# Experts: turning the activations between the two products on VectorE instead of TensorE

**Profile.** The page is one execution under the profiler, slowest core; times in us unless marked ns, Lnnn a source line. Parts: engine busy times, 40 slices in busy tenths (PEclk is TensorE's granted clock), DMA queues, the critical chain, the costliest instruction groups (busy, mean ns, idle before and its releaser), DMA issues. The chain is left out here.

```text
span 2254.8 us, 54992 instructions
## 1 busy us (share of the span) xinstructions
PE 1974.8 (88%) x24283; PEld 1364.1 (60%) x24283; DVE 581.9 (26%) x1486; ACT 402.7 (18%) x1105; POOL 71.6 (3%) x130
## 2 busy tenths in 40 slices
PE   6978577776679999979897698999999999999974
PEld 4755355554557777756565596666866676666643
DVE  2013245454520000023235733211112111111103
ACT  2004233333311000011131321210111111011102
POOL 0000010110000000000000000000000000000001
PEclk9998789999889999989998759999999999999987
DMA  8319699999582323076432008498999889879894
GB/s 267 133 62 387 200 335 300 349 337 271 225 278 95 112 75 131 1 238 235 116 117 65 19 2 326 171 387 327 374 381 387 325 331 361 311 277 401 333 408 156
DMA packets 261145, 541.53 MB, mean 240 GB/s; under 512 B 27445, under 2 KB 70386, under 8 KB 260908
## 3 DMA queue, kind: packets, MB, share of 16 engines
q1 hardware_dynamic: 246086, 490.20, 61.3%
q0 software_dynamic: 13088, 45.49, 5.9%
q10 hardware_dynamic: 1734, 2.32, 0.4%
HBM read 523.22 MB, written 14.75 MB: 239 GB/s over the span
## 5 line engine op out<-in xcount | busy, mean ns | idle before, releaser
L2568 PE MATMUL PS<-moe_ring,moe_X 128*32 128x256 f32 (+1 forms) x5760 | 317.1, 368 | 25.1 <-DMA moe_ring<-in_moe_w 16.6
L2568 PEld LDWEIGHTS PS<-moe_ring,moe_X 128*32 128x32 f32 x5760 | 196.4, 111 | 129.6 <-issue 25.7
L2588 PE MATMUL PS<-moe_ring,moe_HT 128*32 128x256 f32 x4224 | 261.6, 380 | 4.1 <-issue 2.4
L1028 PE MATMUL PS<-H,ffn_ring 128*128 128x320 f32 x704 | 191.9, 436 | 3.5 <-ACT H L238 3.5
L2568 PE MATMUL PS<-moe_ring,H 128*32 128x256 f32 (+1 forms) x3456 | 184.4, 363 | 1.6 <-issue 1.6
L2588 PEld LDWEIGHTS PS<-moe_ring,moe_HT 128*32 128x32 f32 x4224 | 145.2, 110 | 65.9 <-issue 6.4
L1028 PEld LDWEIGHTS PS<-H,ffn_ring 128*128 128x128 f32 x704 | 134.9, 192 | 60.2 <-issue 5.1
L2723 ACT ACTIVATE moe_silu<-PS 128x128 f32<-128x128 f32 (+1 forms) x144 | 38.6, 268 | 662.0 <-PE PS L2568 662.0
L413 PE MATMUL PS<-H,w_ring 128*128 128x320 f32 x512 | 144.9, 446 | 10.8 <-DMA w_ring<-in_w_in_even 5.7
L2568 PEld LDWEIGHTS PS<-moe_ring,H 128*32 128x32 f32 x3456 | 112.2, 110 | 64.3 <-issue 4.0
L741 PE MATMUL PS<-ident,KV 128*128 128x128 f32 x832 | 119.2, 300 | 32.9 <-DMA KV<-in_cache_win_kv 21.9
(11 more groups left out here) (493 smaller groups left out, 1995.5 us busy)
## 6 DMA issues: line engine op xcount, KB each, us to landing
moe_ring<-in_moe_w SPq DMA_DIRECT2D x168, 1024.0 KB, 9.9
moe_ring<-in_moe_w SPq DMA_DIRECT2D x40, 2048.0 KB, 15.5
ada_ring<-in_ada_w SPq DMA_DIRECT2D x24, 2048.0 KB, 14.6
KV<-in_cache_win_kv SPq DMA_DIRECT2D x80, 512.0 KB, 18.7
KV<-in_cache_moba_kv SPq DMA_DIRECT2D x64, 512.0 KB, 14.8
KV<-in_cache_moba_kv POOLq DMA_DIRECT2D x64, 512.0 KB, 10.4
ffn_ring<-in_ffn_w SPq DMA_DIRECT2D x14, 2048.0 KB, 12.1
moe_ring<-in_moe_w SPq DMA_DIRECT2D x32, 512.0 KB, 7.8
```

The lines of the kernel that those rows point to most:

```text
L1028: mm = pe.matmul(PS[:, 2 * (f % 2) + w, 0:TOK], RING[:, (n + w) % R, k, m * P:(m + 1) * P], rhs[:, k, :], start=(k == 0), stop=(k == KT - 1))
L2568: mm = pe.matmul(PS[32 * j:32 * j + 32, i % 2, 0:2 * w].rearrange("p (a n) -> p a n", a=2), X[:, k, UNIT * u:UNIT * (u + 1)], RING[:, slot ...
L2588: mm = pe.matmul(PS[32 * g:32 * g + 32, 3, 0:256], HT[:, i % 2, 32 * j:32 * j + 32], rows[:, 256 * g:256 * (g + 1)], start=(j == 0), stop= ...
```

**Starting point.**

| what | value |
|---|---|
| time, median of 3 runs | 2257.59 us (2257.08 to 2263.29) |
| the profiled execution, its time and its span | 2256.41 us, 2254.8 us |
| TensorE / VectorE / ScalarE busy | 1974.8 (88%) / 581.9 (26%) / 402.7 (18%) us |
| turning products, line 2576 | 1152 instructions, 1442.1 to 2214.4 us, median 273 ns |
| the last weight transfer of the experts lands | 2207.8 us |
| expert weights moved | 168 x 1 MB, 40 x 2 MB, 32 x 0.5 MB, 277 MB in all |

**Task.**

```python
def swiglu(x, w1, w3, w2):
    return jnp.dot(jax.nn.silu(jnp.dot(x, w1)) * jnp.dot(x, w3), w2)
...
    # per expert block a: x_slots of its tokens, then the weighted sum per token
    y = lax.map(lambda a: swiglu(a[0], w1[a[1]], w3[a[1]], w2[a[1]]),
                (x_slots.reshape(n_blocks, MOE_BLOCK, shape[-1]), block_e))
    out = jax.ops.segment_sum(y.reshape(cap, shape[-1]).astype(F32) * slot_gate[:, None], slot_tok, num_segments=n + 1)[:n]
```

**Modification.** TensorE's turn and ScalarE's copy are taken out. VectorE transposes the product with an instruction that turns each block of 32 by 32 in its place, so hidden column 32 k + q of column group j ends on partition 32 j + q, in block k. The rows of the second weight are put on the partitions in the same order: its panel is loaded by four transfers, one for each 32 partitions, and the panel counts 64 on its semaphore instead of 16. The down product of a step now follows the up product of the next one directly. The loop of the late steps is changed in the same way.

```diff
         def load(self, sp, expert, c, kind, slot, semaphore):
...
             else:
-                src = weights("moe_w2")[512 * c:512 * c + width, :].rearrange("(k p) n -> p k n", p=P)
-                sp.dma_start(self.RING[:, slot, 0:width // P].rearrange("p k w n -> p k (w n)"), src).then_inc(semaphore, 16)
+                src = weights("moe_w2")[512 * c:512 * c + width, :].rearrange("(j k q) n -> j q k n", j=4, q=UNIT)
+                for j in range(4):
+                    own = self.RING[UNIT * j:UNIT * (j + 1), slot, 0:width // P].rearrange("p k w n -> p k (w n)")
+                    sp.dma_start(own, src[j]).then_inc(semaphore, 16)
...
-            return sum(32 if PANELS[m][1] < 2 else 16 for m in range(n % R, n + 1, R))
+            return sum(32 if PANELS[m][1] < 2 else 64 for m in range(n % R, n + 1, R))
...
                             pe.wait_ge(panel_in[n % R], landed(n))
                         else:
-                            share = 32 if kind < 2 else 16
+                            share = 32 if kind < 2 else 64
...
-                def turn(e, i):
-                    pe.wait_ge(hid_done, at(e, i + 1))
-                    ge(pe, ht_done, at(e, i))
-                    for j in range(4):
-                        mm = pe.matmul(PS[32 * j:32 * j + 32, 2, 0:P], HID[:, i % 2, 32 * j:32 * j + 32], ident[:], start=True, stop=True)
-                    mm.then_inc(turned, 1)
...
                 for i in range(N):
                     if i + 1 < N:
                         static_up(i + 1)
-                    turn(None, i)
-                    if i:
-                        down(None, i - 1, STEPS[i - 1])
+                    down(None, i, STEPS[i])
                     extras(i)
-                down(None, N - 1, STEPS[N - 1])
...
-                def turned_out(e, i, step):
-                    act.wait_ge(turned, at(e, i + 1))
-                    ge(act, down_done, at(e, i - 1))
-                    if width_of(step[3]) == P:
-                        act.activation(HT[:, i % 2, :], PS[:, 2, 0:P], ACT.Copy).then_inc(ht_done, 1)
...
                 def product(e, i, step):
                     w = width_of(step[3])
                     dve.wait_ge(silu_done, at(e, i + 1))
-                    ge(dve, turned, at(e, i - 1))
-                    if w == P:
-                        last = dve.tensor_tensor(HID[:, i % 2, :], SIL[:, i % 2, :], PS[:, i % 2, w:2 * w], ALU.mult)
...
-                    last.then_inc(hid_done, 1)
+                    dve.tensor_tensor(HID[:, i % 2, 0:w], SIL[:, i % 2, 0:w], PS[:, i % 2, w:2 * w], ALU.mult).then_inc(hid_done, 1)
+                    dve.wait_ge(hid_done, at(e, i + 1))
+                    ge(dve, down_done, at(e, i - 1))
+                    dve.transpose(HT[:, i % 2, 0:w], HID[:, i % 2, 0:w]).then_inc(ht_done, 1)
...
                     if i + 1 < N:
                         product(None, i + 1, STEPS[i + 1])
-                    if i:
-                        static_add(i - 1)
+                    static_add(i)
                     extras(i)
-                static_add(N - 1)
...
```

More of the change, by code:

```diff
@@ L2370, in moe_phase @@
         late_in = [sem(f"moe_late_in{i}") for i in range(LR)]
-        (order_set, up_done, silu_done, hid_done, turned, ht_done, down_done, y_done, sl_set, gathered, xe_out, items_set, chain_sem) = (
-            sem("moe_" + n) for n in ("order_set", "up_done", "silu_done", "hid_done", "turned", "ht_done", "down_done", "y_done",
+        (order_set, up_done, silu_done, hid_done, ht_done, down_done, y_done, sl_set, gathered, xe_out, items_set, chain_sem) = (
+            sem("moe_" + n) for n in ("order_set", "up_done", "silu_done", "hid_done", "ht_done", "down_done", "y_done",
                                       "sl_set", "gathered", "xe_out", "items_set", "chain"))
@@ L2710, in _ @@
                             up(e, i + 1, LATE_STEPS[i + 1], XA)
-                        turn(e, i)
-                        if i:
-                            down(e, i - 1, LATE_STEPS[i - 1])
-                    down(e, PER - 1, LATE_STEPS[PER - 1])
+                        down(e, i, LATE_STEPS[i])
                     gather_late(e + 2)
@@ L2791, in _ @@
                         silu(None, i + 1, STEPS[i + 1])
-                    turned_out(None, i, STEPS[i])
                     extras(i)
@@ L2800, in _ @@
                             silu(e, i + 1, LATE_STEPS[i + 1])
-                        turned_out(e, i, LATE_STEPS[i])
                     gathered_late(e + 2)
@@ L2964, in _ @@
                             product(e, i + 1, LATE_STEPS[i + 1])
[L2965 to L2971, removed]
+                        u = LATE_STEPS[i][4]
+                        if i == 0:
+                            dve.wait_ge(rows_written[NG - 2], 64 * len(GROUPS[NG - 2]))
+                            dve.wait_ge(late_written, e * 64 + 64)
+                        add(e, i, LATE_STEPS[i], 0, begun.get(u))
+                        begun[u] = i
                         if i == 4:
@@ L2974, in _ @@
                             one_hot(0, EXTRA, POSX[:, :, bass.ds(e + 1, 1)]).then_inc(late_sl, 1)
-                    add(e, PER - 1, LATE_STEPS[PER - 1], 0, begun[LATE_STEPS[PER - 1][4]])
                 dve.wait_ge(g2_out, 4)
```

**Effect.** New time over old: 1.1204, so slower.

The kernel after the change takes 2533.0 us in the median of four runs (2517.0 to 2542.9), against 2258.56 us for the kernel before. The ratio is 1.1204, with a 95% interval of 1.1144 to 1.1265: 274 us, or 12%, slower. The profiled execution has a span of 2515.5 us, 260.7 us more than that of before.

A forecast was written before the change was run, and what follows sets the result against it. TensorE was taken to set most of the experts' stage, weight transfers close behind. Half-rate loads cost 226 us, less 86 slack and about 22 overlap, the 29 saved hidden: 118 us more, 2375 us, range 2230 to 2425.

The forecast's parts named there:

- The rate: Second weight's loads, four transfers over 32 partitions each: about half the rate, costing its 88 MB 226 us more.
- two stores: Basis for half the rate: 512 KB from 128 partitions land in 2.6 us, 256 KB from 64 in 2.9 us.
- the price of the transfers: Ring refill in the experts' stage: second weight at half rate costs 226 us more, overlap takes about 22 us back.
- some overlap between the parts: Four partition parts of each second-weight load: some overlap between them takes about 22 us back.
- The slack: Ring refill, about 1450 to 2208 us: 262 MB at 390 GB/s need 672 of 758 us, leaving 86 us.
- The saved turn: TensorE's turning products in the experts' stage: at most 132 static steps times 0.22 us, 29 us, hidden behind the transfers.
- VectorE's transpose: Between the products in the experts' stage: covered by the next up product, 3.5 us long.
- The other side: Second weight's four parts overlap in the queue at full rate, saved products count: 2232 us; chance of faster 0.22.
- the sum by bytes: Transfers in the ring's refill: 226 us more for the second weight's 88 MB at half rate, about 22 us back.

**Why the prediction was right in its direction and too low in its size.**

**The main cause.** Each panel of the second weight is loaded by four transfers to 32 neighbouring partitions, and such transfers run at about half the rate of one over all 128. With these loads alone put into the kernel before, it took 2540 us; with VectorE's turn and whole loads, 2230 us, 1.2% less than before. The same four transfers of the same size to every fourth partition took 2259 us, the time of before.

**The rate: right, on a thin basis.** The forecast took half the rate from two stores, 512 KB out of 128 partitions in 2.6 us and 256 KB out of 64 in 2.9 us, and priced it at 226 us for the 88 MB of the second weight. Both are stores, and neither is of 32 partitions, so that the figure held is in part luck. The trace after the change has stretches at a full DMA share with 200 to 209 GB/s, where there were about 400 before. In a kernel with the same loads and a quarter of the products, the engines were busy at this low rate for 492 us, at 214 GB/s; the same 105 MB at the 408 GB/s of whole loads would have taken 258 us, so this mode cost 234 us. The 105 MB are more than the 88 MB of the second weight, so some 17 MB of the first weights went in these stretches too.

The Trainium skill's page "SBUF — State Buffer", section "Door 1: The DMA port swizzle", explains such a loss by ways into SBUF: partitions 0 to 31 reach 8 of 16 ports, and it measured 189 GB/s there against 328 over all 128 at 1 MiB. By its map every fourth partition reaches all sixteen, and the run with spread partitions agrees, with 397 GB/s at a DMA share over 0.9. No run here shows the ports themselves. The Trainium skill's same page, in its section "Can I just issue two DMAs to hit both halves?", also says that only one transfer over all 128 partitions reaches all ports; transfers over 32 spread partitions kept the full rate, and the measurement decides.

**The step that failed: the price of the transfers.** The forecast charged the second weight's bytes at half the rate, left all other bytes at the full rate, and said that some overlap between the parts would take about 22 us back, for which it had no row: 226 - 22 = 204 us. The transfers' price was 380 us: with a quarter of the products, where the transfers set the time, the kernel took 2531 us with the split loads and 2150 us with whole ones. 234 us of the 380 are the half rate, so nothing came back. Most of the rest, which the forecast had put at nothing, lies in 188 us during which the engines were idle in part, moving 152 GB/s; at 408 GB/s their 28.6 MB would have taken 70 us, so they cost 118 us. The fast stretches give 23 us more: 340 us at 381 GB/s in place of 408. TensorE had little part in it: in this kernel SyncE waited for it 45 us of 1020. Why the engines stood idle stays open. SyncE was in the midst of an issue nearly all along, but whether the idle engines had requests while an issue took 23 us, the trace doesn't show.

**The slack: about right.** 86 us were taken off, because the transfers had waited for TensorE that long. The kernel before took 2255 us beside the 2150 us of the whole loads with a quarter of the products: 104 us. The forecast's 118 us are 204 - 86; measured, 380 - 104 = 276 us stand beside the 274 us of the change. This agreement is no check of the two terms apart, since 276 us is the difference 2531 - 2255: it says that the change takes the time of its transfers alone, with all of the products or a quarter of them.

**The saved turn: right, and hidden.** 29 us were expected of the missing turning products, at 0.22 us for each of 132 steps, and they were to vanish behind the transfers. With whole loads and VectorE's transpose the kernel came to 2230 us, 29 us under before (20 to 35 by the interval of the ratio). In the change nothing of it is left: the split loads take 2540 us with TensorE's turn and 2533 us without it, within each other's spread. VectorE's transpose, 0.31 us long, was covered, as was said: TensorE waited for it 2 us in all with whole loads, and 22 us in the change. VectorE was busy for 11 to 20 us of each 100 in the stretches of before, not 13 to 20; nothing hangs on it.

**The other side.** The way to a faster kernel was that the four parts keep the full rate, at 2232 us. Its condition failed, and its price was right as far as two runs apart show: four parts that do keep the rate, over every fourth partition, took no longer than one transfer, and the turn with whole loads took 2230 us.

**What to carry to other kernels.**

When a change of layout cuts a load by partitions, price the load before the compute that it saves: here 29 us were won on TensorE and over 300 lost in the transfers. A permutation between two products can often be put on the side where it is free, here in which columns the first product reads, so that the weight's load stays whole; and where a load must be cut, cut it along the rows or over spread partitions, which kept the full rate here. Slow transfers in a shared queue can cost more than their own bytes: the sum by bytes said 204 us here, and a kernel with most of the compute taken out showed 380.

**What the runs showed of the hardware that was not expected.**

- Two rates at one DMA share: 401 and 200 GB/s both stand beside a share of 1.03 to 1.05. The share tells that engines are occupied and not how well; GB/s must be read with it.
- Among the slow transfers the engines stood idle in part, though SyncE was in the midst of an issue nearly all along: 188 of 1020 us with a share up to 0.9, against 4 of 640 us with whole loads.
- 32 partitions spaced by four move as fast as 128: 397 GB/s against 401 at a share over 0.9, and 2258.8 us against 2258.6 us in all.
- The up product read its moving operand in runs of 32 columns at the price of one run: the median of its instruction was 379 ns in both forms.
- TensorE's granted clock fell to the lower of its two levels, 1.2 GHz (0.50 in the profile), while it waited for weights, in 224 of 1005 stretches of 1 us against 21 of 740 before, and no cost of it is seen: with the split loads and a quarter of the products, at a clock of 0.56 to 0.60, the time was the same.
